# Delta rule: the first inverse level by an identity product, state and right side by ScalarE and GpSimd

**Trace summary.** One profiled execution on the slowest core, in us unless ns is written; L12 is line 12 of the kernel. 1 busy time (PEld: TensorE's weight loads), 2 busy tenths in 40 slices (PEclk: granted clock), 3 DMA queues, 4 the chain that ended last, 5 costly groups with the idle time before them and its releaser, 6 DMA issues.

```text
span 3740.3 us, 50657 instructions
## 1 busy us (share of the span) xinstructions
PE 3668.1 (98%) x21121; PEld 2968.0 (79%) x21121; DVE 2148.3 (57%) x3262; ACT 1580.2 (42%) x2544; POOL 81.5 (2%) x85
## 2 busy tenths in 40 slices
PE   8999888899999999999999999999999999999998
PEld 5887677778888878888788889888787788788887
DVE  5641677775345578757588564366655266555333
ACT  5451666634333444435353452333443333434333
POOL 0000121000000000000000000000000000000000
PEclk9999999999999999999999999999999999999999
DMA  5124321324322222222222222222222222223222
GB/s 197 46 74 107 83 59 39 116 91 108 110 92 95 96 80 80 91 95 94 87 80 91 96 91 87 89 85 85 82 93 94 93 85 81 83 92 117 96 96 85
DMA packets 118490, 340.27 MB, mean 91 GB/s; under 512 B 20072, under 2 KB 31864, under 8 KB 118136
## 3 DMA queue, kind: packets, MB, share of 16 engines
q1 hardware_dynamic: 116024, 331.52, 26.1%
q0 software_dynamic: 2240, 5.51, 0.7%
HBM read 318.47 MB, written 20.06 MB: 91 GB/s over the span
## 4 chain that ended last, share of the span: by engine, by line
PE 94%; DVE 3%; ACT 2%; issue 1%; DMA 0%; SPq 0%; ACTq 0%; DVEq 0%
PE ps L329 54%; PE ps L307 28%; PE ps L1324 1%; PE ps L808 1%; PE ps L2815 1%; PE ps L1032 1%; PE ps L1675 1%; PE ps L1642 1%; DVE n_s L1764 1%; PE ps L1335 1%; DVE g_D L1508 0%; PE ps L2250 0%; PE ps L2277 0%; ACT n_s L1709 0%; PE ps L2239 0%
## 5 line engine op out<-in xcount | busy, mean ns | idle before, releaser
L329 PE MATMUL ps<-a,w_hi 128*128 128x512 f32 (+1 forms) x6064 | 1838.0, 388 | 2.5 <-ACT l_vf L2657 0.8
L329 PEld LDWEIGHTS ps<-a,w_hi 128*128 128x128 f32 x6064 | 1110.0, 188 | 260.5 <-issue 10.6
L329 PE MATMUL ps<-a,w_lo 128*128 128x512 f32 (+1 forms) x3032 | 1147.3, 385 | 0.0
L268 DVE TENSOR_TENSOR w_lo<-w_raw,w_hi 128x1024 fp32r<-128x1024 f32 x539 | 658.0, 1221 | 397.8 <-ACT w_hi L263 395.1
L263 ACT ACTIVATE w_hi<-w_raw 128x1024 fp32r<-128x1024 f32 x539 | 563.6, 1050 | 516.7 <-DMA w_raw<-in_w_mlp 323.9
L329 PEld LDWEIGHTS ps<-a,w_lo 128*128 128x128 f32 x3032 | 562.5, 188 | 119.7
L307 PE MATMUL ps<-h_hi,w_hi 128*128 128x512 f32 x1528 | 485.4, 399 | 0.0
L307 PE MATMUL ps<-h_hi,w_lo 128*128 128x512 f32 x1528 | 479.1, 395 | 0.0
L307 PE MATMUL ps<-h_lo,w_hi 128*128 128x512 f32 x1528 | 478.8, 395 | 0.0
L374 DVE TENSOR_TENSOR h_lo<-u_sq,h_hi 128x512 fp32r<-128x512 f32 x192 | 132.9, 692 | 461.4 <-ACT h_hi L364 460.5
L390 DVE TENSOR_TENSOR xT<-xT,ps 128x1024 f32<-128x1024 f32 x191 | 232.9, 1219 | 247.3 <-PE ps L307 246.4
(11 more groups left out here) (392 smaller groups left out, 2962.0 us busy)
## 6 DMA issues: line engine op xcount, KB each, us to landing
w_raw<-in_w_mlp SPq DMA_DIRECT2D x384, 512.0 KB, 3.4
w_raw<-in_w_in SPq DMA_DIRECT2D x107, 512.0 KB, 3.4
w_raw<-in_w_out SPq DMA_DIRECT2D x48, 512.0 KB, 3.4
n_bias<-na_tab SPq DMA_DIRECT2D x36, 256.0 KB, 4.7
xT<-in_x SPq DMA_DIRECT2D x8, 512.0 KB, 8.5
x<-xT SPq DMA_DIRECT2D x2, 2048.0 KB, 8.3
g_row<-gate_rows SPq DMA_DIRECT2D x16, 256.0 KB, 3.3
xT<-x SPq DMA_DIRECT2D x2, 2048.0 KB, 11.8
```

The costliest lines, as they stand in the source:

```text
L268: nc.vector.tensor_tensor(w_lo[u.z][:, :], w_raw[u.z][:, :], w_hi[u.z][:, :].bitcast(F32), ALU.subtract).then_inc(w_split[u.z], 1)
L329: last = nc.tensor.matmul(ps[:, bank, 0:t1 - t0], w[:, k * P:(k + 1) * P], a[:, h, low, k, t0:t1], start=(i_k == 0 and i == 0), stop=(i_k ...
```

**Starting point.**

| what | value |
|---|---|
| median of 3 runs | 3741.86 us |
| profiled execution, own time | 3742.21 us |
| profiled execution, span | 3740.3 us |
| TensorE busy | 3668.1 us (98%) |
| VectorE busy | 2148.3 us (57%) |
| ScalarE busy | 1580.2 us (42%) |
| GpSimd busy | 81.5 us (2%) |
| granted TensorE clock, mean | 0.994 |

**Reference program.**

```python
def gated_delta_chunked(q, k, v, g, beta):
    ...
    gc = jnp.cumsum(g, axis=-1)
    gamma = jnp.exp(jnp.where(lower, gc[..., :, None] - gc[..., None, :], -jnp.inf))
    kb = k * beta[..., None]
    a_mat = jnp.where(strict, jnp.einsum('bhncd,bhnsd->bhncs', kb, k) * gamma, 0.0)
    t_mat = a_mat + jnp.eye(C, dtype=f32)
    u = lax.linalg.triangular_solve(t_mat, v * beta[..., None], left_side=True, lower=True, unit_diagonal=True)
    w = lax.linalg.triangular_solve(t_mat, kb * jnp.exp(gc)[..., None], left_side=True, lower=True, unit_diagonal=True)
    qk = jnp.einsum('bhncd,bhnsd->bhncs', q, k) * gamma
    q_dec = q * jnp.exp(gc)[..., None]
    k_dec = k * jnp.exp(gc[..., -1:] - gc)[..., None]
    g_last = jnp.exp(gc[..., -1])
    ...
    def step(S, inp):
        qd, kd, u_n, w_n, qk_n, gl = inp
        v_new = u_n - jnp.einsum('bhck,bhkv->bhcv', w_n, S)
        o = jnp.einsum('bhck,bhkv->bhcv', qd, S) + jnp.einsum('bhcs,bhsv->bhcv', qk_n, v_new)
        S = S * gl[..., None, None] + jnp.einsum('bhck,bhcv->bhkv', kd, v_new)
        return S, o
```

**Modification.** The first level's transpose becomes a product with an identity on TensorE (`pairs_pe`), read from PSUM. For the state, GpSimd multiplies by the decay and adds; ScalarE copies the increment out of PSUM into a new buffer `g_up`. For the right side ScalarE copies the state term out of PSUM, scaled, into the same buffer, and GpSimd adds it. From step 1 on, the per-head bias of ScalarE's exponentials is added by GpSimd over all heads, and ScalarE takes one exponential per table in place of four. Some semaphores count higher.

```diff
@@ -815,7 +815,11 @@
                 if end and at == 5:
                     pe.wait_ge(nv_act, NV_LAST.index(gbank(1, 2)) + 1)
                     keys_keys(pe, 0, 1)
+                if end and at == 6:
+                    pairs_pe(pe, 0, 0)
             last.then_inc(mm_done[u.z], 1)
+            if end:
+                pairs_pe(pe, 0, 1)
 
         def nv1_act(act):
             for at, b in enumerate(NV_LAST):
@@ -1153,6 +1157,7 @@
         n_of = work.take("n_of", [P, 5, NP, P])
         g_S, g_qd, g_kd, g_vn, g_dec = (both(name, [P, GH, P]) for name in ["g_S", "g_qd", "g_kd", "g_vn", "g_dec"])
         g_qk = both("g_qk", [P, 2, GH, P])
+        g_up = [work.take("g_up0", [P, GH, P]), Region(staged_at + 2048, staged_at + 4096).take("g_up1", [P, GH, P])]
         slots_at = [x_at + 4 * DC * T + 8 * UNIT * z for z in range(SLOTS)]
         n_v = Region(slots_at[1], slots_at[3]).take("n_v", [P, TC, NP * P])
         n_ptr = Region(slots_at[0], slots_at[1])
@@ -1166,7 +1171,7 @@
         N_MAX, N_NEG, N_SUM, N_INV, N_INV2, N_SS, N_R = range(7)
 
         gs_names = ["row0", "t1", "t0", "A", "qk", "qd", "R", "oe", "dec", "dm", "eg", "vn", "ident", "kd", "vb", "row1", "kk", "kq", "kS", "V",
-                    "o", "AT", "kt", "S", "su", "lev", "Dt", "D", "Q", "X", "diag"]
+                    "o", "AT", "kt", "S", "su", "lev", "Dt", "D", "Q", "X", "diag", "up"]
         gs = {name: sem(f"gs_{name}") for name in gs_names}
         na_names = ["s", "m", "neg", "p", "pt", "ptc", "inv", "av", "sq", "ss", "r", "z", "f", "of"]
         na = {name: sem(f"na_{name}") for name in na_names}
@@ -1273,18 +1278,23 @@
             dve.wait_ge(gs["dec"], once(n, d))
             nc.vector.tensor_tensor(g_A[d][:, :, :], pbank(gbank(d, 2)), (g_dec if n else g_dec0)[d][:, :, :], ALU.mult).then_inc(gs["A"], 1)
 
+        def pairs_pe(pe, n, d):
+
+            pe.wait_ge(gs["A"], once(n, d))
+            for h in range(GH):
+                for i in range(2):
+                    part = side(i)
+                    last = nc.tensor.matmul(halves(stacked(gbank(d, 2)), 0, 1 - d)[part, h], g_A[d][part, h, part],
+                                            halves(const("fold").unsqueeze(1), 0, 1 - d)[part, 0], start=True, stop=True)
+            last.then_inc(gs["AT"], 1)
+
         def identity_act(act, d):
             nc.scalar.activation(g_Dc[d][:, :, :], const("fold").unsqueeze(1).to_broadcast([P, GH, GRID]), ACT.Copy).then_inc(gs["ident"], 1)
 
         def first_level(dve, n, d):
 
-            dve.wait_ge(gs["A"], once(n, d))
-            for i in range(2):
-                ins = nc.vector.transpose(g_D[d][side(i), :, :], g_A[d][side(i), :, side(i)])
-            ins.then_inc(gs["AT"], 1)
-            yield
             dve.wait_ge(gs["AT"], once(n, d))
-            nc.vector.tensor_tensor(halves(g_gu[d][:, :, :], 0, 1 - d), halves(g_D[d][:, :, :], 0, 1 - d), lev_mask(0, d), ALU.mult)\
+            nc.vector.tensor_tensor(halves(g_gu[d][:, :, :], 0, 1 - d), halves(stacked(gbank(d, 2)), 0, 1 - d), lev_mask(0, d), ALU.mult)\
                 .then_inc(gs["lev"], 1)
             yield
             dve.wait_ge(gs["ident"], once(n, d))
@@ -1295,15 +1305,40 @@
 
         def exponents_act(act, n, d):
 
+            if n:
+                nc.scalar.activation(four(g_dec[d][:, :, :]), four(g_dec[d][:, :, :]), ACT.Exp).then_inc(gs["dec"], 1)
+                return
             for h in range(GH):
-                t = (g_dec if n else g_dec0)[d][:, h, :]
-                ins = nc.scalar.activation(t, t, ACT.Exp, bias=gcol(G_CUMB, n, d, h))
+                ins = nc.scalar.activation(g_dec0[d][:, h, :], g_dec0[d][:, h, :], ACT.Exp, bias=gcol(G_CUMB, n, d, h))
             ins.then_inc(gs["dec"], 1)
+
+        def masked(n, d):
+
+            return 4 * n - 1 + d
+
+        def shifted(n, d):
+
+            return 4 * n + 1 + d
+
+        def decayed_state(m, d):
+
+            return 4 * m + 3 + d
+
+        def state_of(n, d):
+
+            return 4 * n + 1 + d
+
+        def moved(n, keys, d):
+
+            return 4 * (n - 1) + 2 * keys + d + 1
 
         def factors_of(n, d):
             return g_qk[d][:, n % 2] if n else g_qk0[d][:, :, :]
 
         def factors_act(act, n, d):
+            if n:
+                nc.scalar.activation(four(factors_of(n, d)), four(factors_of(n, d)), ACT.Exp).then_inc(gs["dm"], 1)
+                return
             for h in range(GH):
                 q = factors_of(n, d)[:, h, :]
                 ins = nc.scalar.activation(q, q, ACT.Exp, bias=gcol(G_NCUM, n, d, h))
@@ -1369,7 +1404,7 @@
                 last.then_inc(gs["o"], 1)
 
             def state_keys(n, d):
-                pe.wait_ge(gs["S"], once(n, d))
+                pe.wait_ge(gs["S"], state_of(n, d))
                 heads(gbank(d, 0), g_kT[:, :, toks(chunk_of(n, d))], g_S[d]).then_inc(gs["kS"], 1)
 
             for n, s in gdn_slots():
@@ -1378,7 +1413,9 @@
                     pe.wait_ge(nv_act, TC)
                 if s == 0 and 0 < n < TC:
                     step_out(m, 0)
+                    pairs_pe(pe, n, 0)
                     step_out(m, 1)
+                    pairs_pe(pe, n, 1)
                     for d in range(2):
                         pe.wait_ge(gs["kd"], once(m, d))
                         heads(gbank(d, 0), g_kd[d], g_vn[d]).then_inc(gs["su"], 1)
@@ -1436,7 +1473,7 @@
                         act.wait_ge(gs["V"], once(m, d))
                         identity_act(act, d)
                     for d in range(2):
-                        act.wait_ge(gs["t0"], once(n, d))
+                        act.wait_ge(gs["t0"], shifted(n, d))
                         factors_act(act, n, d)
                 if s == 11 and n >= 0:
                     act.wait_ge(gs["Q"], upper(n, 1, l))
@@ -1447,6 +1484,16 @@
                         for i in range(2):
                             ins = nc.scalar.activation(g_Dt[d][side(i), :, side(i)], g_Dc[d][side(i), :, :], ACT.Copy)
                         ins.then_inc(gs["diag"], 1)
+                if s == 1 and 0 < n < TC:
+                    for d in range(2):
+                        act.wait_ge(gs["su"], once(m, d))
+                        nc.scalar.activation(four(g_up[d][:, :, :]), ps[:, gbank(d, 0), :], ACT.Copy).then_inc(gs["up"], 1)
+                if s in (7, 9) and n > 0:
+                    d = s // 2 - 3
+                    act.wait_ge(gs["kS"], once(n - 1, d))
+                    for h in range(GH):
+                        ins = nc.scalar.activation(g_up[d][:, h, :], pbank(gbank(d, 0))[:, h, :], ACT.Copy, scale=gcol(G_NEGDEC, n, d, h))
+                    ins.then_inc(gs["up"], 1)
                 if s == 5 and n >= 0:
                     for d in range(2):
                         act.wait_ge(gs["qd"], once(n, d))
@@ -1464,7 +1511,7 @@
                         ins.then_inc(gs["kd"], 1)
                 if s == 12 and 0 <= n < TC - 1:
                     for d in range(2):
-                        act.wait_ge(gs["t1"], once(n + 1, d))
+                        act.wait_ge(gs["t1"], shifted(n + 1, d))
                         exponents_act(act, n + 1, d)
                 if s == 13:
                     for d in both_ways(n):
@@ -1527,22 +1574,6 @@
                         else:
                             nc.vector.tensor_scalar(g_Dt[d][side(d), :, side(1 - d)], stacked(gbank(d, 2))[side(d), :, :], -1.0, None, ALU.mult)\
                                 .then_inc(gs["Dt"], 1)
-                if s in (2, 4) and 0 < n < TC:
-                    d = s // 2 - 1
-                    dve.wait_ge(gs["su"], once(m, d))
-                    dve.wait_ge(gs["S"], once(m, d))
-                    for h in range(GH):
-                        ins = nc.vector.scalar_tensor_tensor(g_S[d][:, h, :], g_S[d][:, h, :], gcol(G_LAST, m, d, h),
-                                                             pbank(gbank(d, 0))[:, h, :], op0=ALU.mult, op1=ALU.add)
-                    ins.then_inc(gs["S"], 1)
-                if s in (7, 9) and n > 0:
-                    d = s // 2 - 3
-                    dve.wait_ge(gs["kS"], once(n - 1, d))
-                    dve.wait_ge(gs["vb"], once(n, d))
-                    for h in range(GH):
-                        ins = nc.vector.scalar_tensor_tensor(g_R[d][:, h, :], pbank(gbank(d, 0))[:, h, :], gcol(G_NEGDEC, n, d, h),
-                                                             g_R[d][:, h, :], op0=ALU.mult, op1=ALU.add)
-                    ins.then_inc(gs["R"], 1)
                 if s == 8 and n >= 0:
                     for d in range(2):
                         dve.wait_ge(gs["kq"], once(n, d))
@@ -1563,6 +1594,16 @@
             for d in range(2):
                 nc.gpsimd.tensor_tensor(g_qk0[d][:, :, :], rows_of(0, d), gmask(d, 1), ALU.add).then_inc(gs["t0"], 1)
             for n in range(TC):
+                m = n - 1
+                if n:
+                    for d in range(2):
```

(27 more changed lines are left out.)

**Outcome.** New time over old: 1.0073, so slower.

The changed kernel takes 3770.53 us (median of 6 runs, 3765.96 to 3774.77) against 3743.28 us before (6 runs, 3740.86 to 3745.55). The ratio is 1.0073, with a 95% interval of 1.0062 to 1.0084: 27 us slower, where 9 us less were forecast.

The account below looks back on a forecast made before the run. TensorE was taken as the fullest engine but not closed, busy 32.5 of 36 us early. Minus 1.5 plus 0.9 over seven steps gave minus 4 us, late steps another 4 to 5: 3733 us, range 3718 to 3745.

Parts of the forecast that it names:

- that chain: GpSimd's operations per step, from 6 to 16 of 1.27 us, 20 us of a step of 40, expected to stay hidden.
- ScalarE's copies ahead of the exponentials: Two 0.58 us copies before the attention's exponentials, plus scaled copies of 2.2 us; 0.7 us lost per step after savings.
- The identity products: Sixteen small products on TensorE for the first level's transpose, expected to cost 0.2 us per step.
- The relief of VectorE: State updates, right side and transposes leave VectorE, 6.2 us per step; about 1.5 us per step won, somewhat more late.
- those 12.0 us: TensorE's wait, over six to seven steps, for VectorE's mask between a level's two products; most was expected back.
- The way to the other side: ScalarE copies ahead of attention, extra GpSimd handover before slot 10: 2.5 us lost per step against 1.5 won, 3749 us.

**Why the prediction was wrong.**

The forecast was 3733 us, from 3742 us; the changed kernel took 3770.5 us, 27 us more than before. The main cause is that the work taken from VectorE came back as three costs in TensorE's order, about 39 us together, against a relief of about 12 us:

- **GpSimd holding up VectorE.** The forecast gave GpSimd's sixteen operations per step no cost: "that chain should stay hidden, since the state is wanted only in slot 7". This step failed. The results were indeed in time (no product of TensorE waited for GpSimd, and its weight loads waited 1.0 us in all), but the forecast left out what GpSimd does to VectorE while it works. Operations on four numbers per partition, which stand ahead of the next level's transposes, waited for the end of GpSimd's operation: their scaling took 0.94 us on average instead of 0.17 us. Ten such GpSimd operations per step added to the kernel before, with unused results, cost 7.6 us; with GpSimd's operations of the changed kernel only delayed until that scaling is done, 10 to 11 us came back. In both runs the first step from one solve to the next shows more of it than any other step, 4.3 and 4.5 us.
- **ScalarE's copies ahead of the exponentials.** The mechanism was named, but sized at 0.7 us per step, 5 us in all. With the copies of the state's increment moved two slots later as well (both repairs in one kernel, 3743.4 us), another 16 us came back, 2.3 us per step. The wait for the transposed copies had gone from 4.6 to 10.4 us, in an early step from 0.67 to 1.63 us. The larger part is TensorE's clock: right behind that wait the granted clock was 0.51 over 3 us, and 1.00 at the same place once the copies were moved. The missing clock (one minus the granted clock, times the length, over the seven steps between the solves; an estimate) fell from 24 to 3 us by that move, and TensorE's waits from 36 to 28 us. The forecast had no term for the clock. How a wait leads to a lower clock is read from the traces, not from a run that changes the clock alone.
- **The identity products.** Sized at 0.2 us per step; they take 1.3 us, 0.66 us for each group of 16, at a place where TensorE hardly waits (before, three waits of 0.4 to 0.8 us in seven steps). Alone in the kernel before they cost 11.5 us, and taking them out of the kernel with both repairs gave 12.2 us. The 1.8 us of transposes that they replaced ran on VectorE beside TensorE's output products and state increment, and taking them away showed no gain.
- **The relief of VectorE.** Forecast at 1.5 us per step and more late. The size was of the right order: with VectorE's transposes kept and both repairs made, the kernel takes 3731.2 us, 11.7 us less than before. That this is close to the forecast of 3733 us is luck, since it is another kernel than the one forecast. The place was wrong. "I expect most of those 12.0 us back", the wait for the mask, did not come true (16.4 us before, 18.2 us in that fastest kernel, over 290 us). What is gone is the wait of the attention's scores, 4.7 us, ahead of which the state's blocks of 1.1 us stood, and about 5 us of missing clock; product X of level 3 comes 1.1 us earlier.

In the changed kernel as measured, the seven steps between the solves are together 26.5 us longer than before. The identity products account for 9 us, and TensorE's waits and the missing clock grew by about 10 us each, together a little more than the whole, since the three overlap.

The way to the other side that was written down, 3749 us by handovers through ScalarE and GpSimd, had one right part (ScalarE) and missed the identity products, GpSimd's hold on VectorE and the clock. The three costs do not add up one by one: moving the copies alone changed nothing (3769.8 us), because GpSimd's operations then met more of VectorE's small ones, which took 0.46 to 0.90 us on average.

The Trainium skill (SBUF — State Buffer, "SBUF: two separate sides") says that VectorE and GpSimd share one pair of ports, which whoever starts first holds for the whole instruction, against a VectorE operation with two SBUF inputs or in a two-port mode. The traces agree: the small scaling started 0.05 us after GpSimd's addition, at 448.85 us, and ended with it, at 450.09 us to 450.06 us, while masks that read PSUM kept their 0.29 us.

**What to carry to other kernels.**

Before work goes to GpSimd, list the VectorE operations that will run at the same time, the tiny ones too: a scaling of 0.17 us within SBUF took up to 1.24 us behind GpSimd, and what stands behind it in order waits as well. Taking work off a busy engine gains nothing if it lands on the engine that sets the time (TensorE's identity products) or in front of what that engine waits for (ScalarE's copies): place it by slot, where the receiving engine is idle and its result not yet wanted. When one repair alone shows nothing, look at the marks inside the step, and not only at the total, before dropping it; a second cost can have moved into the gap. And read the granted clock beside the waits of the engine that sets the time: here a longer wait of 1 us was followed by 3 us at half clock.

**What the runs showed of the hardware.**

- The delay depends on the operation. Under GpSimd's operations a `tensor_scalar` of 128x4 within SBUF took up to 1.24 us (0.94 us on average over 13) for 0.17 us, and a `tensor_tensor` of 128x4 up to 0.78 us (1.15 us in the run that moved the copies alone) for 0.16 us, while a reciprocal of 128x4 (0.18 us at 481.59 us, within the state sums at 479.81 to 482.31 us), stream transposes (0.44 us) and operations with a PSUM input (0.29 us) took what they take alone.
- GpSimd's 128x512 operation of two full SBUF tiles takes 1.27 us, and one with a gate column broadcast over 128 elements 1.04 us.
- Sixteen products of 64x64 by 32 columns in the two diagonal quarters of TensorE's array took 0.66 us, and 32 products of the same size over all four quarters 0.67 us: half as many products for the same time.
- Behind a wait of TensorE of 1.63 us the granted clock fell from 1.00 to 0.51 over 3 us, which is the level of 1.2 GHz, and 32 products of 64x64 by 32 columns took 1.08 us for 0.67 us. Behind a wait of 0.67 us at the same place, in the kernel with GpSimd's operations delayed and the copies moved, it stayed at 1.00.
